# Row norms around a partial mean, unmasked paired attention heads, and a reordered retention stage in a two-block transformer kernel

## What was changed

Four things are changed together. (1) Retention: two rotations are formed beside each of the first four value tiles, head 0's scores and decays beside later ones; the last four head outputs get PSUM banks of their own, the last two heads' transposes move into the first gate tile, and the decay matrices are combined on VectorE (a narrower multiply) in place of GpSimd. (2) Mixer attention: queries 0 to 127 take only keys 0 to 127, so a head has 384 score columns in place of 512, and branch c's heads go in pairs, one on each half of the 128 rows or columns of the array; eight rounds in place of twelve, with 8 to 14 weight products per round. The scaling of the delta rule's q and k moves ahead of the first softmax. (3) Layer norm: the second token block's squares are taken around twice the mean of its first half, one half early, and corrected by a few one-column operations; the block is normed on VectorE alone, in even and odd 128-column blocks, each turned as it comes. (4) The high and low parts of the weight tiles beside a norm are cast in halves.

```diff
...
-            values("ret_qkv", 0, h_hi, h_lo, 4, 8, 8, after=rotated)
-            pe.wait_ge(sums_taken, group("ret_qkv", 0, 16) + 2)
-            pe.wait_ge(rot_taken, 8)
-
             def ret_scores(h, part):
 
                 if part == 0 and h:
                     pe.wait_ge(att_decayed, h)
+                elif part == 0:
+                    pe.wait_ge(rot_taken, 8)
                 for kb in range(3 * part, 3 * part + 3):
...
+            def beside_value(u):
+
+                if u < 4:
+                    rotated(2 * u)
+                    rotated(2 * u + 1)
+                elif u == 5:
+                    ret_scores(0, 0)
+                    ret_scores(0, 1)
+            values("ret_qkv", 0, h_hi, h_lo, 4, 8, 8, after=beside_value)
+            pe.wait_ge(sums_taken, group("ret_qkv", 0, 16) + 2)
...
-            for j in range(18):
+            for j in range(16):
                 h, q = j // 4, j % 4
-                if j < 16:
-                    if q == 0:
-                        pe.wait_ge(att_decayed, h + 1)
-                    if j >= 3:
-                        pe.wait_ge(ho_normed, j - 2)
-                    keys = [(kb, kb) for kb in range(4)] if q < 2 else [(kb, 4 + kb) for kb in range(2)]
-                    for n, (kb, ka) in enumerate(keys):
-                        ins = mm(ps[:, HO_BANK[j % 3], :], att[:, h % 2, ka, (q % 2) * P:(q % 2) * P + P], V[:, h, kb, :],
-                                 start=n == 0, stop=n == len(keys) - 1)
-                    ins.then_inc(ho_ready, 1)
+                if q == 0:
+                    pe.wait_ge(att_decayed, h + 1)
+                if 3 <= j < 12 or j == 15:
+                    pe.wait_ge(ho_normed, j - 2)
+                keys = [(kb, kb) for kb in range(4)] if q < 2 else [(kb, 4 + kb) for kb in range(2)]
+                for n, (kb, ka) in enumerate(keys):
+                    ins = mm(ps[:, HO_BANK[j], :], att[:, h % 2, ka, (q % 2) * P:(q % 2) * P + P], V[:, h, kb, :],
+                             start=n == 0, stop=n == len(keys) - 1)
+                ins.then_inc(ho_ready, 1)
                 if j >= 2:
                     head_turned(j - 2)
                 if q == 1 and h < 3:
                     ret_scores(h + 1, 0)
                     ret_scores(h + 1, 1)
-            pe.wait_ge(ho_copied, 16)
-            wide("ret_g", 0, h_hi, h_lo, TT)
+            pe.wait_ge(ho_copied, 12)
+            wide("ret_g", 0, h_hi, h_lo, TT, early=lambda u: (head_turned(14), head_turned(15)) if u == 0 else None)
...
+                def heads_of(r):
+
+                    return [(0, r)] if r < 4 else [(a, 2 * (r - 4) + a) for a in range(2)]
+
                 def scores(r):
                     if r >= 2:
-                        pe.wait_ge(b_max, layer * 12 + r - 1)
-                    for qb in range(2):
-                        if r < 4:
-                            q, k = qkb[:, r, qb * P:qb * P + P], qkb[:, 4 + r, :]
-                        else:
-                            h = r - 4
-                            rows = slice(64 * (h % 2), 64 * (h % 2) + 64)
-                            kv = h // 4
-                            q, k = qc[rows, h // 2, qb * P:qb * P + P], kc[rows, 0 if kv == h % 2 else 1, :]
-                        ins = mm(ps[:, 4 + r % 2, qb * T:qb * T + T], q, k, start=True, stop=True)
+                        pe.wait_ge(b_max, layer * 8 + (r - 1 if r < 4 else r))
+                    for cols, q0, keys in ((slice(0, P), 0, slice(0, P)), (slice(P, 3 * P), P, slice(0, T))):
+                        for a, h in heads_of(r):
+                            if r < 4:
+                                b, q, k = 4 + r % 2, qkb[:, h, q0:q0 + P], qkb[:, 4 + h, keys]
+                            else:
+                                rows = HALVES[a]
+                                b, q, k = 4 + a, qc[rows, h // 2, q0:q0 + P], kc[rows, 0 if h // 4 == a else 1, keys]
+                            ins = mm(ps[:, b, cols], q, k, start=True, stop=True)
                     ins.then_inc(b_s, 1)
 
                 def turn(r):
-                    pe.wait_ge(b_prob, layer * 12 + r + 1)
+                    pe.wait_ge(b_prob, layer * 8 + r + 1)
                     if r >= 2:
-                        pe.wait_ge(b_copied, layer * 12 + r - 1)
-                    for kb in range(2):
-                        for qb in range(2):
-                            ins = nc.tensor.transpose(ps[:, 6 + r % 2, kb * T + qb * P:kb * T + qb * P + P],
-                                                      TT2[:, r % 2, qb, kb * P:kb * P + P], ident)
+                        pe.wait_ge(b_copied, layer * 8 + (r - 1 if r < 4 else r))
+                    for a, h in heads_of(r):
+                        b = 6 + r % 2 if r < 4 else 6 + a
+                        for n, own in enumerate((slice(0, P), slice(P, T), slice(T, 3 * P))):
+                            ins = nc.tensor.transpose(ps[:, b, n * P:n * P + P], TT2[:, r % 2, a, own], ident)
                     ins.then_inc(b_turned, 1)
 
                 def mix(r):
-                    pe.wait_ge(b_copied, layer * 12 + r + 1)
+                    pe.wait_ge(b_copied, layer * 8 + r + 1)
                     if r >= 2:
-                        pe.wait_ge(b_taken, layer * 12 + r - 1)
-                    for kb in range(2):
-                        if r < 4:
-                            v = vb[:, kb, r * P:r * P + P]
-                        else:
-                            h = r - 4
-                            v = vc[:, kb, 0 if h // 4 == h % 2 else 1, :]
-                        ins = mm(ps[:, 2 + r % 2, 0:T], v, PT2[:, r % 2, kb, :], start=kb == 0, stop=kb == 1)
+                        pe.wait_ge(b_taken, layer * 8 + r - 1)
+                    for q0, n, kb, start, stop in ((0, 0, 0, True, True), (P, 1, 0, True, False), (P, 2, 1, False, True)):
+                        for a, h in heads_of(r):
+                            if r < 4:
+                                o, v = ps[:, 2 + r % 2, q0:q0 + P], vb[:, kb, r * P:r * P + P]
+                            else:
+                                o, v = ps[HALVES[a], 2 + r % 2, q0:q0 + P], vc[:, kb, h // 4 * 64:h // 4 * 64 + 64]
+                            ins = mm(o, v, PT2[:, r % 2, a, n * P:n * P + P], start=start, stop=stop)
                     ins.then_inc(b_o, 1)
                 scores(0)
-                for r in range(14):
-                    if r < 11:
+                for r in range(10):
+                    if r < 7:
                         scores(r + 1)
-                    products(4)
-                    if 1 <= r < 13:
+                    some = BESIDE_HEADS[r]
+                    products(some // 2)
+                    if 1 <= r < 9:
                         turn(r - 1)
-                    products(4)
+                    products(some - some // 2)
                     if r >= 2:
                         mix(r - 2)
-                pe.wait_ge(b_copied, layer * 12 + 12)
+                pe.wait_ge(b_copied, layer * 8 + 8)
...
+            def split_halves(phase, layer):
+
+                for half in range(2):
+                    next_hi(0, PH[phase][0] + PH[phase][2] - 2 + SPLIT, layer * (NL // 4), half)
+
             def layer_norm(n, phase, layer, j):
 
                 s, turn = PH[phase][0] + PH[phase][2] - 1 + SPLIT, layer * (NL // 4)
-                for tb in range(2):
-                    own = slice(tb, tb + 1)
-                    act.wait_ge(mu_ready, n * 2 + tb + 1)
-                    fn(unused[:], x_tok[:, tb], ACT.Square, bias=negmu[:, own], accum_out=inv_std[:, own])
-                    act.drain()
-                    fn(inv_std[:, own], inv_std[:, own], ACT.Ln, scale=1.0 / D, bias=eps_col[:, 1:2])
-                    act.drain()
-                    fn(inv_std[:, own], inv_std[:, own], ACT.Exp, scale=-0.5).then_inc(rstd_ready, 1)
-                    if tb == 0:
-                        next_hi(0, s, turn, 0)
+                act.wait_ge(mu_ready, n * 2 + 1)
+                fn(unused[:], x_tok[:, 0], ACT.Square, bias=negmu[:, 0:1], accum_out=inv_std[:, 0:1])
                 act.drain()
-                fn(z_shift[:, 0:1], negmu[:, 1:2], ACT.Identity, scale=inv_std[:, 1:2])
+                fn(inv_std[:, 0:1], inv_std[:, 0:1], ACT.Ln, scale=1.0 / D, bias=eps_col[:, 1:2])
                 act.drain()
-                fn(x_tok[:, 1, 512:D], x_tok[:, 1, 512:D], ACT.Identity, scale=inv_std[:, 1:2], bias=z_shift[:, 0:1]
-                   ).then_inc(z_rest, 1)
+                fn(inv_std[:, 0:1], inv_std[:, 0:1], ACT.Exp, scale=-0.5).then_inc(rstd_ready, 1)
+                act.wait_ge(part_mu, n + 1)
+                fn(unused[:, 0:512], x_tok[:, 1, 0:512], ACT.Square, bias=lnt[:, 0:1], accum_out=lnt[:, 4:5]
+                   ).then_inc(s0_ready, 1)
+                act.wait_ge(sums_taken, group(phase, layer, 4) + 2)
```

(213 more changed lines are left out.)

62 lines of the change are left out of this document (23 added, 39 removed).

## The computation

```python
def retention_output(o, g, norm_g, w_out):      # first block, 4 heads, after decayed q k^T v
    mu = mean(o, -1); var = mean((o - mu) ** 2, -1)
    return ((o - mu) * rsqrt(var + EPS) * norm_g * silu(g)) @ w_out

def second_block(x, ...):                       # d = 1024, alpha = sqrt(2)
    for l in range(2):
        x = layer_norm(alpha * x + 0.5 * swiglu_2(x, w_ff1_in[l], w_ff1_out[l]), ln1_g[l], ln1_b[l])
        mix = hybrid_mixer(x, ...)
        x = layer_norm(alpha * x + mix, ln2_g[l], ln2_b[l])
        x = layer_norm(alpha * x + 0.5 * swiglu_2(x, w_ff2_in[l], w_ff2_out[l]), ln3_g[l], ln3_b[l])

# hybrid_mixer: a gated delta rule (branch a), and two attentions over chunks of 64 tokens:
#   branch b: 4 heads of 128, chunk n sees chunks 0..n, with a relative bias
#   branch c: 8 heads of 64 (2 key/value heads), chunk n sees chunks n-2..n, ALiBi slopes and a sink
# so queries 0..127 see no key of 128..255
```

## Baseline

| | |
|---|---|
| time before, median of 3 runs | 3143.03 us (3139.57 to 3143.15) |
| profiled execution, own time | 3138.17 us |
| its span | 3136.4 us |
| TensorE busy | 2994.8 us (95%) |
| VectorE busy | 1922.9 us (61%) |
| ScalarE busy | 1200.9 us (38%) |
| GpSimd busy | 59.3 us (2%) |
| TensorE's share of the chain that ended last | 85% |

### Its profile

How to read it: one execution, slowest core, us unless ns; L and a number is a source line. 1 busy time by engine, 2 the same in 40 slices (tenths; PEclk the granted TensorE clock), 3 DMA queues, 4 the chain that set the end, 5 groups by cost and what they waited for, 6 DMA issues and landing times.

```text
span 3136.4 us, 50161 instructions
## 1 busy us (share of the span) xinstructions
PE 2994.8 (95%) x20144; PEld 2671.1 (85%) x20144; DVE 1922.9 (61%) x2583; ACT 1200.9 (38%) x1313; POOL 59.3 (2%) x41
## 2 busy tenths in 40 slices
PE   8999999999989889999999998999999999999998
PEld 5786787887867689999989887998899898888996
DVE  5844566666657655465557867654555477776554
ACT  5211224221144354343343533544434344425444
POOL 0300000000000000010000000000100000000000
PEclk9999999999999989999999999999999999999999
DMA  7420233454522134455544323545454543234554
GB/s 281 171 85 27 108 141 130 166 172 150 181 74 80 54 134 176 170 195 177 201 172 176 108 96 134 186 177 192 176 186 177 213 161 135 95 128 156 186 187 148
DMA packets 72106, 475.16 MB, mean 151 GB/s; under 512 B 8016, under 2 KB 9200, under 8 KB 20112
## 3 DMA queue, kind: packets, MB, share of 16 engines
q1 hardware_dynamic: 58352, 418.47, 37.0%
q10 hardware_dynamic: 11520, 41.95, 4.0%
q0 software_dynamic: 2080, 12.57, 1.1%
HBM read 471.91 MB, written 1.05 MB: 151 GB/s over the span
## 4 chain that ended last, share of the span: by engine, by line
PE 85%; DVE 5%; issue 4%; ACT 2%; DVEq 2%; DMA 1%; POOLq 1%; POOL 0%; ACTq 0%; SPq 0%
PE ps L409 21%; PE ps L411 20%; PE ps L410 20%; PE ps L415 5%; PE ps L417 5%; PE ps L416 5%; PE ps L682 1%; DVE w_lo L1704 1%; PE ps L657 1%; PE ps L1065 1%; PE ps L1042 1%; POOLq L365 1%; PE ps L769 1%; POOL DM L366 0%; PE ps L788 0%
## 5 line engine op out<-in xcount | busy, mean ns | idle before, releaser
L1704 DVE TENSOR_TENSOR w_lo<-raw,w_hi 128x2048 fp32r<-128x2048 f32 x371 | 860.0, 2318 | 674.1 <-ACT w_hi L1229 671.5
L1229 ACT CAST w_hi<-raw 128x2048 fp32r<-128x2048 f32 x375 | 714.8, 1906 | 1274.0 <-PE ps L411 869.1
L409 PE MATMUL ps<-l_hi,w_hi 128*128 128x256 f32 x2896 | 835.8, 289 | 13.9 <-DVE l_lo L1838 5.8
L410 PE MATMUL ps<-l_lo,w_hi 128*128 128x256 f32 x2896 | 825.7, 285 | 0.0
L411 PE MATMUL ps<-l_hi,w_lo 128*128 128x256 f32 x2896 | 825.6, 285 | 0.0
L409 PEld LDWEIGHTS ps<-l_hi,w_hi 128*128 128x128 f32 x2896 | 562.4, 194 | 26.4 <-issue 20.7
L410 PEld LDWEIGHTS ps<-l_lo,w_hi 128*128 128x128 f32 x2896 | 562.5, 194 | 0.3
L411 PEld LDWEIGHTS ps<-l_hi,w_lo 128*128 128x128 f32 x2896 | 562.1, 194 | 0.0
L409 PE MATMUL ps<-h_hi,w_hi 128*128 128x512 f32 (+1 forms) x1088 | 388.6, 357 | 23.3 <-DVE h_lo L1765 15.9
L410 PE MATMUL ps<-h_lo,w_hi 128*128 128x512 f32 (+1 forms) x1088 | 383.4, 352 | 0.0
L411 PE MATMUL ps<-h_hi,w_lo 128*128 128x512 f32 (+1 forms) x1088 | 382.9, 352 | 0.0
(11 more groups left out here) (443 smaller groups left out, 4107.2 us busy)
## 6 DMA issues: line engine op xcount, KB each, us to landing
raw<-in_ws SPq DMA_DIRECT2D x396, 1024.0 KB, 4.8
aT<-in_aw ACTq DMA_DIRECT2D x80, 512.0 KB, 3.5
ln_rows<-in_lnrow POOLq DMA_DIRECT2D x4, 1024.0 KB, 7.2
X<-in_xt SPq DMA_DIRECT2D x1, 2048.0 KB, 16.0
dist<-in_ret_dist POOLq DMA_DIRECT2D x1, 2048.0 KB, 14.1
relB<-in_relb POOLq DMA_DIRECT2D x2, 1024.0 KB, 7.2
c_rows<-in_crow POOLq DMA_DIRECT2D x1, 1024.0 KB, 8.3
out<-X SPq DMA_DIRECT2D x1, 1024.0 KB, 4.8
```

Of the source, the lines that this page charges most:

```text
L409: mm(out_, w_hi[:, s % SPLIT, blk], rhs_hi, start=start, stop=False)
L410: mm(out_, w_hi[:, s % SPLIT, blk], rhs_lo, start=False, stop=False)
L1229: nc.scalar.copy(w_hi[:, s % SPLIT], raw[:, raw_slot(s)]).then_inc(hi_done, 1)
L1704: tt(w_lo[:, raw_slot(s)], raw[:, raw_slot(s)], w_hi[:, s % SPLIT].bitcast(F32), ALU.subtract).then_inc(lo_done, 1)
```

## A guess before measuring

The prediction took TensorE, busy 95% of the span, to bound the kernel. It summed 14 us (retention), 7 us (mixer) and 5 us (norms) to a 26 us gain, giving 3117 us, range 3101 to 3134.

## Timing with the edit

Slower: a run takes 0.80% more time than it did.

The kernel became slower: 3165.47 us (median of 4 runs, 3163.63 to 3166.18) against 3142.95 us before, a ratio of 1.0080 (95% interval 1.0068 to 1.0092). The profiled execution after took 3166.18 us, with a span of 3164.4 us. The profiled execution before took 3138.17 us, 4.8 us under its median, so the two spans differ by 28.0 us where the medians differ by 22.5.

A forecast was written before the change was run, and what follows sets the result against it.

The forecast's parts named there:

- its three terms: Whole kernel: gains of about 14 us in retention, 7 us in the mixer and 5 us in the norms.
- I count 2, and charge 3 us for VectorE ... coming close to its limit: Mixer: overlapping pairs might give up to 5 us, counted as 2; 3 us charged for VectorE, busy 54.54 of 65 us.
- The rival that the prediction named: Mixer: paired heads' chain uncovered for half of 9.8 us in eight rounds, +39 us, about 3163 us; slower had chance 0.05.
- The size of the mixer's gain: Mixer: masking cuts 512 columns to 384, 0.32 us per head, 7.8 us for 24 heads, at 0.216 us per score product.
- the wait ahead of the first head output: Retention: 12.4 us before the first head output, 5.2 of it scores; covering the rest with weight products gives 7 us.
- the wait behind the last head product: Retention: 9.8 us from last head product to first gate product, nearly all waiting; covering it with weight products gives 7 us.
- its decays: Retention: VectorE gains the decays, which were expected to fit beside the tiles.
- A gain of 0.8 us in each of six: Norms: half the squares leave the chain and some small operations enter it; 0.8 us per norm, 5 us in all.

## Afterwards

### Why the prediction was wrong

The prediction was 3117 us, a gain of 26 us; the kernel took 3165.47 us, 22.5 us more than before. The total turned on the mixer, one of its three terms; the norms, a smaller one, went the other way too.

**Main cause: the mixer's new order of work closes a loop over three engines.** With pairs of heads there are 8 rounds in place of 12, and a weight tile is split (ScalarE casts the high part, VectorE subtracts) in nearly every round in place of every second one. In VectorE's order the subtraction of a round stands ahead of the next softmax, and it waits for a cast that ScalarE does only after its exponents, the copy of the transposes and the gate of that round. TensorE's scores come first in its round and wait for that softmax, with the transposes and products behind them. So every paired round takes 14 to 15 us, TensorE idles for 25.4 us in layer 0, and the stretch grows from 71.8 to 93.8 us (95.1 in layer 1). With the mixer alone put back the kernel took 3115.23 us; with the pairs kept and only VectorE's subtraction moved one round later it took 3100.42 us, 65 us less than the changed kernel, and VectorE's wait for the casts fell from 40.2 to 0.5 us. With single masked heads and a subtraction in every second round it took 3104.18 us. So the loop needs both the pairs' denser schedule and the place of one instruction in VectorE's order, and moving that instruction alone opens it; pairs by themselves do not hold TensorE.

**The step that failed: "I count 2, and charge 3 us for VectorE ... coming close to its limit".** The mixer was forecast to gain 7 us: 7.8 from the masked columns, 2 from the overlap of pairs, less 3 charged for VectorE. VectorE was weighed by its busy time (54.54 of 65 us), as if it could only run out of time. It did not: it is busy for 45.07 of 93.82 us, less than before. What counts in a round that several engines hand on is the sum of the serial steps from one wait to the next; scores 1.7, products, mixing and transposes 4.8, the copy and the gate 1.3, cast 1.8, subtraction 2.3 and softmax 2.6 make the 14.5 us of the trace. The rival that the prediction named, a paired chain left uncovered in eight rounds, at 3163 us, came in kind, within 3 us of the time, and was given a chance of 0.05. That the time is so near is in part luck: 39 us were priced for the mixer, from half of a stretch of 9.8 us that was mostly work, and 49 us were lost in the traces, while the rest gained 21 us in place of 19; and the link that left the chain uncovered, the subtraction ahead of the softmax, was not named. Its chance was not worked out: that needed the order of waits on each engine to be followed through two rounds of the new code.

**The clock added to it.** Of the 33.0 us that layer 0's stretch loses against the kernel with the later subtraction, 10.2 us is not idle time: the same TensorE instructions are busy for 68.40 in place of 58.25 us, at a mean granted clock of 0.84 in place of 1.00, with products 0.21 us apart in place of 0.12 after each wait. The prediction priced waits at their length alone. The Trainium skill, "TensorE: Matmul & The Clock Gate", section "HAM oscillation — how this bites in real kernels", describes short stretches of products between DMA waits that each begin at the lower clock; this trace agrees, with waits for another engine, at 0.74 in a round of 14.5 us.

**The size of the mixer's gain was too small.** The prediction took 7.8 us for all 24 heads, at 0.216 us per score product. But the 24 entries in 5.18 us are 12 products, each recorded twice, so scores and mixing cost twice as much as was taken, and the same sum comes to 13 us. With single masked heads the two stretches are together 12.9 us shorter than before (64.96 and 65.83 us against 71.83 and 71.85). With pairs and the subtraction moved, TensorE's busy time in layer 0 is 58.25 us against 70.07 before: 11.8 us for one layer, with the overlap of the pairs in it; both stretches together are 20.7 us under before.

**Retention: more was gained than forecast, and most of it by a term that the prediction did not have.** 14 us were forecast, 7 from the wait ahead of the first head output and 7 from the wait behind the last head product; the gate tiles start 24.5 us earlier. The first wait is 11.1 us shorter (12.4 to 1.3), but 5.2 us of that are head 0's scores, which now lengthen the value tiles, so it gave 5.9 us. The second gave 4.7 us (69.0 to 64.3 from the first head output to the first gate product): the prediction took the 9.8 us behind 320.45 for waiting, but that row is only the last head product on the chain, and TensorE is busy with two more head outputs and transposes for 6.3 us of it. So the two terms were each too large, 10.6 us together.

The other 13.9 us come from the value tiles, which end 8.7 us earlier with the 5.2 us of scores beside them, and there the traces show GpSimd. Chain of waits before, ahead of the second value tile:

```profile
160.67 4.65 POOLq L365
...
165.46 2.36 POOL DM L366
...
171.13 2.30 DVE w_lo L1704
...
173.48 0.58 PE ps L415
```

VectorE waited 9.8 us for GpSimd's last decay matrix, and TensorE 7.0 us in turn for the low part of a weight tile. Three earlier subtractions ran beside a GpSimd operation and took 5.0 us each in place of 2.3, as in these rows of GpSimd and VectorE:

```profile
134.68 4.59 POOL L364 TENSOR_TENSOR expd<-expd,dist 128x2048 f32<-128x2048 f32 x1 [17.04 <-ACT expd L1411]
...
136.44 4.99 DVE L1704 TENSOR_TENSOR w_lo<-raw,w_hi 128x2048 fp32r<-128x2048 f32 x1 [3.30 <-ACT w_hi L1229]
```

From 60 us to the end of the value tiles TensorE waited 12.0 us for low parts before, and not at all after, with the decays on VectorE; the other 1.9 us fit the lower granted clock behind the longest wait (0.83 from 160 to 180 us). No run puts the decays back alone, and the change also spreads other VectorE work differently over these tiles, so this part is read from the traces and not shown by a run. GpSimd is busy for 2% of the span, and the prediction priced its decays only as more work for VectorE.

**Norms: the sign was wrong.** A gain of 0.8 us in each of six was forecast, from nearly 9 us between the last product and the second transposes of the last norm. That way was 5.1 us: the products' end was put at 3114.85, a row of the chain, but TensorE's own rows have the last of them start at 3118.53:

```profile
3118.53 0.39 PE L417 MATMUL ps<-w_hi,fh_lo 128*128 128x512 f32 x1
```

In the first norm 0.7 us was lost (8.55 against 7.82 us from the last product to the next phase's first), 3.6 us over all six. The squares did leave the end of the chain, but the operations that replace them stand in VectorE's order ahead of the norming of block 0, which needs none of them, and the weight halves now both come ahead of block 0's mean, which is 0.87 us later against the last product. With only block 0's norming moved ahead of the correction, the way is 7.40 us, the six norms take 56.2 us (58.6 before the change, 62.2 after), and the kernel takes 3157.87 us: the new norm then gains 2.4 us of the 5 forecast. It is the same mistake as in the mixer, in small: work was counted, and not what stands ahead of what on an engine that runs in order.

### What to carry to other kernels

When heads or tiles are merged into fewer, larger rounds, walk each engine's order through two rounds and add up the serial steps from one wait to the next; the round can't be shorter than that sum, however idle the engines are. An operation that waits for another engine's work of the same round belongs behind whatever the next round needs, or a round later. An engine's last row on the chain is not the last work of that engine: before a stretch is called waiting, look at the engine's own rows or its busy time in it (6.33 of 9.79 us here). Price a wait that recurs on TensorE at more than its length when the granted clock falls after it: here 10.2 us on top of 22.8.

### What the runs showed of the hardware

Two heads on separate halves of the array took as long as one. In the kernel with single heads, layer 0's chain shows a head's scores (4 records) and mixing products (6 records):

```profile
1752.26 0.80 PE ps L1068 x6
1753.06 0.85 PE ps L1045 x4
```

In the kernel with pairs and the later subtraction, two heads take the same time with twice the records:

```profile
1759.55 0.86 PE ps L1045 x8
...
1772.93 0.81 PE ps L1068 x12
```

So the scores on 64 rows each, and the mixing products on 64 columns each, overlap almost entirely. The Trainium skill says so in "TensorEngine Tiling (Array Packing)", section "Key Properties": tiles of the array load weights and multiply independently of each other. These rows agree, for 64-row and for 64-column halves with fp32 operands.
